# Attention units of a fused layer kernel: another unit order, wider value rows, and the two heads handed over one by one

## What was changed

The context units of all four pairs come first in the list, then the 32 latent units in the order of before. The value windows hold all 512 columns in a row, so 16 transfers in rows of 2 KB take the place of 64; each column group has a semaphore, and only latent units of pair 0 wait for theirs. SyncE's list becomes: masks, table 0, window 0, table 1, window 1, table 2, windows 2 and 3, the wait for all, masks, tables 3 to 23. The diagonal matrices go: the inverses themselves, repeated over 64 columns, are the weights of L937, and the identity is what moves. GpSimd prepares the tables one after the other, and issues one store of zeros after each table from table 6 on. `turn` waits for each head's weights on its own and signals after the first three blocks and after the last. ScalarE copies 384 columns after the first signal and 512 after the second; its order is turned_out(u), weigh(u+1), inverse_out(u-1), so it weighs one unit ahead, not two. VectorE's order is invert(u), turned_out(u), mixed_out(u-1), biased_least(u+2). In `score` the cached keys of the second head come first.

```diff
-    s.v_window = view(21604, 4 * 16 * P).rearrange("p (a c r d) -> p a c r d", a=4, c=4, r=4)
+    s.v_window = view(21604, 16 * NA_W).rearrange("p (c r d) -> p c r d", c=4, r=4)
-    s.at_diag = [view(2560 + 2 * P * i, 2, P) for i in range(2)]
@@ def attention_units():
+    out = [(hp, None, None) for hp in range(NA_H // 2)]
     for hp in range(NA_H // 2):
         out += [(hp, r, c) for r in range(2) for c in range(4)]
-        out.append((hp, None, None))
@@ SyncE
+            def load_window(c):
+                for i in range(4):
+                    at = (i % 2) * GRID + WINDOWS[c]
+                    sp.dma_start(s.v_window[i * 32:(i + 1) * 32, c], s.v_tm[at:at + 32, 1 + i // 2:NT:2, :]).then_inc(windows_in[c], 16)
...
             load_table(0)
-            load_windows(0, (0,))
+            load_window(0)
             load_table(1)
+            load_window(1)
             load_table(2)
-            load_windows(1, (1, 2, 3))
-            sp.wait_ge(windows_in[0], 16 * 16)
-            sp.wait_ge(windows_in[1], 16 * 48)
+            load_window(2)
+            load_window(3)
+            for c in range(4):
+                sp.wait_ge(windows_in[c], 64)
@@ GpSimd
-            pool.wait_ge(windows_in[0], 16 * 16)
-            pool.wait_ge(windows_in[1], 16 * 48)
-            nc.gpsimd.memset(s.zero_rows, 0.0).then_inc(zero_set, 1)
-            for u in range(U):
-                spread_inverse(u)
-                for k in range(PREPARED, len(tables)):
-                    if first_use[k] - 3 == u:
-                        prepare(k)
-            pool.wait_ge(zero_set, 1)
-            for i in range(OVER):
-                pool.dma_start(d["slot_rows"][...], s.zero_rows).then_inc(rows_zeroed, 16)
+            for k in range(PREPARED, len(tables)):
+                prepare(k)
+                if k == ZERO_AFTER:
+                    for c in range(4):
+                        pool.wait_ge(windows_in[c], 64)
+                    nc.gpsimd.memset(s.zero_rows, 0.0).then_inc(zero_set, 1)
+                    pool.wait_ge(zero_set, 1)
+                i = k - ZERO_AFTER
+                if 0 <= i < OVER:
+                    pool.dma_start(d["slot_rows"][...], s.zero_rows).then_inc(rows_zeroed, 16)
@@ ScalarE
             def turned_out(u):
-                act.wait_ge(turned, u + 1)
-                n = 7 * P if u in table_of else P
-                nc.scalar.copy(s.weights[u % 3][:, 0:n], landed(u)[:, 0:n]).then_inc(act_out, 1)
+                if u in table_of:
+                    act.wait_ge(turned, 2 * u + 1)
+                    nc.scalar.copy(s.weights[u % 3][:, 0:LOCAL], landed(u)[:, 0:LOCAL])
+                a, b = (LOCAL, KEYS + PAST) if u in table_of else spans(u)[0]
+                act.wait_ge(turned, 2 * (u + 1))
+                nc.scalar.copy(s.weights[u % 3][:, a:b], landed(u)[:, a:b]).then_inc(act_out, 1)
...
             weigh(0)
-            weigh(1)
             for u in range(U):
                 turned_out(u)
+                if u + 1 < U:
+                    weigh(u + 1)
                 if u >= 1:
                     inverse_out(u - 1)
-                if u + 2 < U:
-                    weigh(u + 2)
@@ VectorE
             biased_least(1)
-            invert(0)
             for u in range(U):
+                invert(u)
                 turned_out(u)
                 if u >= 1:
                     mixed_out(u - 1)
-                if u + 1 < U:
-                    invert(u + 1)
                 if u + 2 < U:
                     biased_least(u + 2)
@@ TensorE, score
+                nc.tensor.matmul(out[:, KEYS:KEYS + PAST], q[1], s.kcT[half(1), hp, :], start=True, stop=True).then_inc(cached_done, 1)
                 nc.tensor.matmul(out[:, 0:LOCAL], q[0], keys[half(0)], start=True, stop=True)
-                nc.tensor.matmul(out[:, KEYS:KEYS + PAST], q[1], s.kcT[half(1), hp, :], start=True, stop=True).then_inc(cached_done, 1)
@@ TensorE, turn
-                pe.wait_ge(weighed, 2 * (u + 1))
+                pe.wait_ge(least, 2 * (u + 1))
                 for h in range(2):
-                    for at, _ in key_blocks(u, h):
+                    pe.wait_ge(weighed, 2 * u + h + 1)
+                    for b, (at, _) in enumerate(key_blocks(u, h)):
                         tr = nc.tensor.transpose(landed(u)[:, at:at + P], s.weights[u % 3][:, at:at + P], s.ident)
+                        if h == 0 and (b == 2 or u not in table_of):
+                            tr.then_inc(turned, 1)
                 tr.then_inc(turned, 1)
@@ TensorE, mix
-                pe.wait_ge(spread, u + 1)
+                pe.wait_ge(inverse, u + 1)
...
-                    nc.tensor.matmul(o[half(h), P:2 * P], s.ones[:, 0:HEAD], s.at_diag[u % 2][:, h, :], start=True, stop=False,
+                    nc.tensor.matmul(o[half(h), P:2 * P], s.at_inv[u % 4][:, h:h + 1].to_broadcast([P, HEAD]), s.ident, start=True, stop=False,
                                      skip_group_check=True)
```

More of the change, by code:

```diff
@@ L697, in stage_attention @@
     sem = s.sem
-    masks_in, windows_in = [sem(f"masks_in{i}") for i in range(2)], [sem(f"v_windows_in{i}") for i in range(2)]
+    masks_in, windows_in = [sem(f"masks_in{i}") for i in range(2)], [sem(f"v_window_in{i}") for i in range(4)]
     bias_in, bias_ready, zeros_set = [sem(f"bias_in{i}") for i in range(3)], sem("bias_ready"), sem("bias_zeros_set")
@@ L701, in stage_attention @@
     turned, act_out, dve_out = sem("at_turned"), sem("at_act_out"), sem("at_dve_out")
-    inverse, spread, mixed, inverse_read, mixed_read = [sem("at_" + n) for n in ("inverse", "spread", "mixed", "inverse_read", "mixed_read")]
+    inverse, mixed, inverse_read, mixed_read = [sem("at_" + n) for n in ("inverse", "mixed", "inverse_read", "mixed_read")]
     zero_set, rows_zeroed = sem("zero_rows_set"), sem("rows_zeroed")
@@ L716, in stage_attention @@
     last_use = {k: max(u for u in table_of if table_of[u] == k) for k in range(len(tables))}
-    PREPARED = 3
+    PREPARED, ZERO_AFTER = 3, 6
+    assert len(tables) - ZERO_AFTER >= OVER
     def spans(u):
@@ L745, in key_blocks @@
             return [(spans(u)[h][0], s.v_tm[:, 0, cols])]
-        near = [((0, KEYS + PAST)[h] + b * P, s.v_window[:, hp, c, r + b, h * HEAD:(h + 1) * HEAD]) for b in range(3)]
+        near = [((0, KEYS + PAST)[h] + b * P, s.v_window[:, c, r + b, cols]) for b in range(3)]
         return near + [((LOCAL, KEYS)[h] + b * P, s.vc_tm[:, b, cols]) for b in range(PAST // P)]
@@ L793, in prepare @@
                 nc.gpsimd.tensor_tensor(near, s.at_mask[r][ty].unsqueeze(1).to_broadcast([P, 2, LOCAL]), near, ALU.subtract).then_inc(bias_ready, 1)
[L795 to L800, removed]
             for i in range(3):
@@ L805, in _ @@
                 prepare(k)
-            pool.wait_ge(windows_in[0], 16 * 16)
-            pool.wait_ge(windows_in[1], 16 * 48)
-            nc.gpsimd.memset(s.zero_rows, 0.0).then_inc(zero_set, 1)
-            for u in range(U):
-                spread_inverse(u)
-                for k in range(PREPARED, len(tables)):
-                    if first_use[k] - 3 == u:
-                        prepare(k)
-            pool.wait_ge(zero_set, 1)
-            for i in range(OVER):
-                pool.dma_start(d["slot_rows"][(N_EXP * CAP) + i * P:(N_EXP * CAP) + (i + 1) * P, :], s.zero_rows).then_inc(rows_zeroed, 16)
+            for k in range(PREPARED, len(tables)):
[7 more added lines that the diff above has]
+                if 0 <= i < OVER:
+                    pool.dma_start(d["slot_rows"][(N_EXP * CAP) + i * P:(N_EXP * CAP) + (i + 1) * P, :], s.zero_rows).then_inc(rows_zeroed, 16)
             pool.wait_ge(rows_zeroed, 16 * OVER)
@@ L865, in turned_out @@
             def turned_out(u):
-                dve.wait_ge(turned, u + 1)
+                dve.wait_ge(turned, 2 * (u + 1))
                 a, b = (7 * P, 10 * P) if u in table_of else spans(u)[1]
@@ L931, in mix @@
                     pe.wait_ge(mixed_read, u - 1)
[L932 to L935, removed]
+                if u in table_of and units[u][0] == 0:
+                    pe.wait_ge(windows_in[units[u][2]], 64)
                 for h in range(2):
-                    nc.tensor.matmul(o[half(h), P:2 * P], s.ones[:, 0:HEAD], s.at_diag[u % 2][:, h, :], start=True, stop=False,
+                    nc.tensor.matmul(o[half(h), P:2 * P], s.at_inv[u % 4][:, h:h + 1].to_broadcast([P, HEAD]), s.ident, start=True, stop=False,
                                      skip_group_check=True)
```

## The computation

```python
# context tokens: dense attention among the 128 context tokens
p = softmax(q @ k.T * d**-0.5);  o = p @ v
# latent tokens: one softmax over a neighbourhood and 256 cached context keys
s_loc = q @ k_near.T * scale + bias      # 8 grid rows x 16 columns, clamped; bias learned, -inf outside
s_ctx = q @ k_ctx.T * scale              # 256 cached keys
p = softmax(concat([s_loc, s_ctx]))
o = p[..., :n_loc] @ v_near + p[..., n_loc:] @ v_ctx
```

## The kernel as it stood

| what | value |
|---|---|
| median of 3 runs | 1899.09 us |
| profiled execution | 1901.72 us, its span 1899.8 us |
| attention stage, first instruction to next stage's first matmul | 408.8 to 659.8 us |
| TensorE busy over the span | 1496.1 us (79%) |
| VectorE, ScalarE, GpSimd busy | 799.5, 601.7, 276.4 us |
| mean granted TensorE clock | 0.909 |

### Profiler output for the unedited kernel

How to read it: one execution, slowest core, us unless ns; L and a number is a source line. 1 busy time by engine, 2 the same in 40 slices (tenths; PEclk the granted TensorE clock), 3 DMA queues, 4 the chain that set the end, 5 groups by cost and what they waited for, 6 DMA issues and landing times. The chain is left out here.

```text
span 1899.8 us, 35900 instructions
## 1 busy us (share of the span) xinstructions
PE 1496.1 (79%) x15686; PEld 1251.0 (66%) x15686; DVE 799.5 (42%) x1233; ACT 601.7 (32%) x952; POOL 276.4 (15%) x269
## 2 busy tenths in 40 slices
PE   6599999842888496777839996299999999999940
PEld 1599999831666325666724553199899889988940
DVE  0611442151444244555433335254655555555625
ACT  2511221151455332232221111233544445344411
POOL 0400000001333204322460001300000000000012
PEclk9699999965999798999979996599999999999975
DMA  8300020034222460000024126356666566666526
GB/s 298 91 24 21 23 67 23 8 74 106 61 51 51 174 248 30 4 4 4 4 65 161 57 69 243 68 179 221 244 214 229 211 245 229 224 214 222 187 114 229
DMA packets 131636, 237.17 MB, mean 125 GB/s; under 512 B 31349, under 2 KB 57717, under 8 KB 131477
## 3 DMA queue, kind: packets, MB, share of 16 engines
q1 hardware_dynamic: 117076, 184.50, 29.6%
q0 software_dynamic: 9792, 33.57, 4.7%
q10 hardware_dynamic: 4608, 16.78, 2.2%
HBM read 196.34 MB, written 34.28 MB: 121 GB/s over the span
## 5 line engine op out<-in xcount | busy, mean ns | idle before, releaser
L2319 PE MATMUL psum<-hgT_high,unit_high 128*128 128x256 f32 x1024 | 291.0, 284 | 2.0 <-ACT hgT_high L2229 2.0
L2320 PE MATMUL psum<-hgT_low,unit_high 128*128 128x256 f32 x1024 | 291.0, 284 | 0.0
L2321 PE MATMUL psum<-hgT_high,unit_low 128*128 128x256 f32 x1024 | 290.9, 284 | 0.0
L2274 DVE TENSOR_TENSOR unit_low<-arena,unit_high 128x2048 fp32r<-128x2048 f32 x96 | 214.3, 2288 | 77.9 <-ACT unit_high L2223 77.9
L2319 PEld LDWEIGHTS psum<-hgT_high,unit_high 128*128 128x128 f32 x1024 | 197.8, 193 | 3.0 <-ACT hgT_high L2229 2.4
L2223 ACT CAST unit_high<-arena 128x2048 fp32r<-128x2048 f32 x96 | 177.4, 1917 | 66.8 <-PEq L2646 56.5
L2320 PEld LDWEIGHTS psum<-hgT_low,unit_high 128*128 128x128 f32 x1024 | 197.8, 193 | 0.6
L2321 PEld LDWEIGHTS psum<-hgT_high,unit_low 128*128 128x128 f32 x1024 | 197.8, 193 | 0.0
L589 PE MATMUL psum<-w_high,hT_high 128*128 128x256 f32 (+3 forms) x504 | 143.0, 284 | 11.7 <-DVE w_low L546 11.7
L589 PE MATMUL psum<-w_high,hT_low 128*128 128x256 f32 (+3 forms) x504 | 143.5, 285 | 0.0
L589 PE MATMUL psum<-w_low,hT_high 128*128 128x256 f32 (+3 forms) x504 | 143.2, 284 | 0.0
(11 more groups left out here) (283 smaller groups left out, 2805.1 us busy)
## 6 DMA issues: line engine op xcount, KB each, us to landing
arena<-in_w_gate SPq DMA_DIRECT2D x32, 1024.0 KB, 9.5
arena<-in_w_up SPq DMA_DIRECT2D x32, 1024.0 KB, 5.4
arena<-in_w_down SPq DMA_DIRECT2D x32, 1024.0 KB, 8.2
arena<-in_w_ada SPq DMA_DIRECT2D x12, 2048.0 KB, 10.4
slot_rows<-arena ACTq DMA_DIRECT2D x32, 512.0 KB, 4.5
arena<-in_rpb_table SPq DMA_DIRECT2D x192, 48.0 KB, 2.0
arena<-in_x_sample SPq DMA_DIRECT2D x16, 512.0 KB, 11.9
w_whole<-in_w_in SPq DMA_DIRECT2D x8, 1024.0 KB, 5.3
```

What stands on the lines that cost most here:

```text
L2274: nc.vector.tensor_tensor(s.unit_low[j % UNIT_X], s.unit_x[j % UNIT_X], s.unit_high[j % UNIT_H].bitcast(F32), ALU.subtract).then_inc(low_d ...
L2319: nc.tensor.matmul(out, w[0], x[0], start=first, stop=False)
L2320: nc.tensor.matmul(out, w[0], x[1], start=False, stop=False)
L2321: return nc.tensor.matmul(out, w[1], x[0], start=False, stop=last)
```

## Expected

A ring through ScalarE's list bound the steady stretch, SyncE's list the start, late zero stores the end. Savings of 21 (end), about 27 (cycle) and 39 (start, context units), 87.4, gave about 1812; 8-in-10 range 1801 to 1837.

## Timing with the edit

Change in run time: -4.9%.

The changed kernel takes 1804.36 us (median of 4 runs, 1802.2 to 1807.76) where the kernel before takes 1897.18 in the same comparison: a ratio of 0.9513, 95% interval 0.9489 to 0.9537. The forecast was 1812, range 1801 to 1837. The profiled execution took 1807.76 us, its span 1806.0.

A forecast was written before the change was run, and what follows sets the result against it.

The forecast's parts named there:

- stage start to table 3 ready: Start of the attention stage: windows landed at about 434.5, table 3 ready at 444; 35.2 us.
- table 3 ready to turn(9), with 2 for the clock: Unit 8's least value and weighing, rest of its turn, mix(7), score(10), plus 2 us for half clock; 8.2 us.
- turn(9) to turn(35), with 2 for a dip: Steady stretch: 26 cycles of 4.31, 112.1 us, plus 2 us for one dip of TensorE's clock; 114.1 us.
- turn(35) to the next stage: Stage's end: turn 1.24, two mixes 2.92, result copies 0.9, barrier 1, zeros stored meanwhile; 6.1 us.
- the ring: Steady stretch before: copy, score, VectorE's first head, ScalarE's two heads, next copy; 5.29 us a unit, no longer binding after.
- Its sum, 4.31: TensorE's list for one steady unit: score 1.61, turn 1.24, mix 1.46; a gain of 0.98 a unit.
- VectorE's ring: Steady stretch: VectorE's work for a unit, about 4.1 us, just under TensorE's 4.31, slack 0.2.
- Rival 1: Steady cycle does not reach TensorE's bound: 4.8 a unit gives 1825, 5.29 gives 1837; chance 0.2.
- their landing: Value windows at the start: 4.2 MB at 385 GB/s take 10.9 us, landed at about 434.5.
- Its 4 us: Windows by the port rule, 218 GB/s at best: they take 19 us and land about 4 us later.
- Rival 2: Windows move no faster than before, table 3 and all behind it come 30 us later: 1842; chance 0.08.
- GpSimd would wait for tables in the steady stretch: A sign that the prediction is wrong, in the steady stretch; no size given.

The follow-up runs named there:

- run 1: Changed kernel with score's near keys of the first head again before the cached keys of the second: 1815.29 us, ratio 0.9547 to the kernel before.
- run 3: Changed kernel with ScalarE's list in the order of before, weighing two units ahead: 1837.46 us, ratio 0.9659 to the kernel before.
- run 5: Changed kernel with each value window transfer cut into four of 128 columns, 64 transfers in rows of 512 bytes: 1829.89 us, ratio 0.9632.
- run 8: Changed kernel with the 14 stores of zeros issued after the last mix, as before: 1831.3 us, ratio 0.9633 to the kernel before.
- run 4: Changed kernel with each context unit back behind the latent units of its pair: 1815.34 us, ratio 0.9546 to the kernel before.
- run 2: Changed kernel with turn waiting for both heads' weights and ScalarE copying 896 columns at once: 1811.03 us, ratio 0.9522 to the kernel before.
- run 10: Changed kernel with tables 0 and 1 first, then windows split between SyncE's and GpSimd's queues, table 2 behind SyncE's windows: 1804.68 us, ratio 0.9505.

## Review

### Why the prediction was right

The stage was forecast at 163.6 us (572.4 - 408.8) and took 164.3. That it came within 0.7 is luck: two of its terms were 10.1 too short together, and one was 9.1 too long. What was right is which list binds in each part.

| term | forecast | measured | off |
|---|---|---|---|
| stage start to table 3 ready | 35.2 | 42.9 | +7.7 |
| table 3 ready to turn(9), with 2 for the clock | 8.2 | 10.6 | +2.4 |
| turn(9) to turn(35), with 2 for a dip | 114.1 | 105.0 | -9.1 |
| turn(35) to the next stage | 6.1 | 5.9 | -0.2 |

*The steady cycle.* The step that ScalarE's order breaks the ring and that TensorE's own list is next held: runs 1 and 3. Its sum, 4.31, is exact for the old order of score; the change of that order had been left as a bound (4.15), where it gives 0.23 a unit and the cycle, 4.08, passed even that bound. Of the 9.1 us, 25 such units make 5.7. The last of the 26 cycles has no score in it and took 2.9, which the sum had overlooked: 1.4. No dip of the clock came: 2.0. With VectorE's ring at about 4.1 by my sum, 4.08 leaves it next to no slack, yet no wait for it shows. Rival 1 did not happen.

*The windows.* The mis-sized term is their landing: from the nearest row, 385 GB/s for rows of 2 KB, I had 10.9 us of transfer beside 10.4 of issue. One queue moves 211, so 4.2 MB take 20, and the wait for all ended 7 us later. Here the Trainium skill's rule, "SBUF — State Buffer", section "Door 1: The DMA port swizzle", 218 GB/s for a transfer over 32 partitions, named the size; the trace agrees with 211. I weighed it as 4 us and left it out of the sum because the row spoke otherwise; but that row was of transfers over 128 partitions, and nearness in bytes a row was not nearness in what bound them. Its 4 us were short of 7 too. Beside the windows each of the tables 1 and 2 took 4.6 to 4.7 us to issue and not 3.8, and an issue of a window 0.8 and not 0.65; how much of the missing 3 us that is was not measured by a run of its own. Rival 2, no faster than before, is what run 5 made: 23.7 more.

*Behind table 3.* The sum went from unit 8's weighing straight to score(10). VectorE's list has biased_least(8) ahead of the copy of unit 7, which score(9) waits for, so a whole score more lies behind table 3: the weights of unit 8 were ready at 453.3 and its turn began at 455.5. No run moves that copy; the 2.2 us are read from the trace. The 12.2 us wait, for which I had less than 10, let the clock fall, which I had put at 2 us. Against full clock score(9), turn(8) and mix(7) took 1.1, 1.1 and 0.6 longer.

*The end and the context units.* 22.0 us by run 8, where 21 were forecast; 8.0 by run 4. The handover head by head, by run 2, is within 1 us of nothing, as the sum had it at no place.

*A sign that said nothing.* Among the signs of being wrong stood that GpSimd would wait for tables in the steady stretch. It did, 16 times in 475:565 and for 49.2 us in all, and TensorE never waited in it: a table's preparation still came in time.

*The rest of the kernel.* The median, 1804.4, lies in the range, but 7.6 under the 1812 and just outside the forecast's own 1805 to 1822. The stage does not explain that; it was 0.7 longer than forecast. The whole gained 92.8 by the medians, the stage 86.7 by the two profiles. Of the 7.2 by which the rest of the spans differs, 3.1 lie in the DeltaNet scan and 3.2 in the experts, neither touched. In the profiles of the twelve runs the rest is 1637.4 to 1646.2 us against 1648.9 of the one profile of before, and what makes the difference is open. The prediction had no term for it.

### What to carry to other kernels

Before the longest chain is costed, write each engine's list for one unit and ask, for each instruction that another engine waits for, what stands ahead of it: here one exchange in ScalarE's list was worth 26 us and splitting a copy nothing, and a copy queued behind a stalled reduction put one more group of matmuls into the stall. When two things share a PSUM bank and the second must wait, issue the first one at the head of the group: 0.23 us a unit, 6.3 us over the stage. Size a transfer by a row over as many partitions and between the same memories, not by the same bytes a row.

### What was not expected of the hardware

Copies over 32 partitions in rows of 2 KB move 210 GB/s on one queue with the engines' share at 1.07; the share says busy, not fast. The same bytes on two queues that write different halves of the partitions moved 277 to 288 with SyncE and ScalarE as issuers, in one execution each, and 236 with SyncE and GpSimd. And an issue can take several times as long beside another queue: SyncE's issue of one such transfer went from a median of 0.8 us in the changed kernel to a mean of 2.0 in run 10. That a full queue holds it back is a guess.
